# The conformer stage woven into the delta rule, with h in device memory, in a two-layer hybrid encoder

### What is the reference?

```python
D_MODEL, BATCH, SEQ, DEPTH = 1024, 8, 4096, 2      # DN_HEADS 4, dk = dv = 128, CHUNK 64
...
def gated_delta_chunked(q, k, v, g, beta):
    ...
    diff = g[..., :, None] - g[..., None, :]
    decay = jnp.where(incl, jnp.exp(jnp.where(incl, diff, 0.0)), 0.0)

    k_beta = k * beta[..., None]
    lmat = jnp.where(strict, jnp.einsum('bhncd,bhnsd->bhncs', k_beta, k) * decay, 0.0)
    eye = jnp.eye(CHUNK, dtype=jnp.float32)
    rhs = jnp.concatenate([v * beta[..., None], k_beta * jnp.exp(g)[..., None]], axis=-1)
    sol = lax.linalg.triangular_solve(eye + lmat, rhs, left_side=True, lower=True,
                                      unit_diagonal=True)
    value, k_cum = sol[..., :dv], sol[..., dv:]

    attn = jnp.einsum('bhncd,bhnsd->bhncs', q, k) * decay
    ...
    def step(state, inp):
        val_n, kc_n, a_n, qd_n, kd_n, dl_n = inp
        v_new = val_n - jnp.einsum('bhcd,bhde->bhce', kc_n, state)
        o_n = jnp.einsum('bhcd,bhde->bhce', qd_n, state) + jnp.einsum('bhcs,bhse->bhce', a_n, v_new)
        state = state * dl_n[..., None, None] + jnp.einsum('bhcd,bhce->bhde', kd_n, v_new)
        return state, o_n

    ...
def hybrid_mixer(h, w_in, qkv_conv_w, a_log, dt_bias, dn_norm_w, w_dn_out,
                 cf_conv_w, cf_conv_b, cf_ln_w, cf_ln_b, w_cf_out, gate_b, w_out):
    bsz, seq, _ = h.shape
    ...
    proj = h @ w_in
    qkv, z_a, a_lg, b_lg, cf_val, cf_glu, z_b, gate_lg = jnp.split(proj, pts, axis=-1)

    qkv = jax.nn.silu(depthwise_conv_centred(qkv, qkv_conv_w))
    q = qkv[..., :DN_QK].astype(jnp.float32).reshape(bsz, seq, DN_HEADS, DN_DK)
    k = qkv[..., DN_QK:2 * DN_QK].astype(jnp.float32).reshape(bsz, seq, DN_HEADS, DN_DK)
    v = qkv[..., 2 * DN_QK:].astype(jnp.float32).reshape(bsz, seq, DN_HEADS, DN_DV)
    q = l2_normalize(q)
    k = l2_normalize(k)
    a_lg = a_lg.astype(jnp.float32).reshape(bsz, seq, N_DIR, DN_HEADS)
    g = -jnp.exp(a_log.astype(jnp.float32)) * jax.nn.softplus(a_lg + dt_bias.astype(jnp.float32))
    beta = jax.nn.sigmoid(b_lg.astype(jnp.float32).reshape(bsz, seq, N_DIR, DN_HEADS))
    o_fwd = gated_delta_chunked(q, k, v, g[:, :, 0], beta[:, :, 0])
    flip = lambda t: jnp.flip(t, axis=1)
    o_bwd = flip(gated_delta_chunked(flip(q), flip(k), flip(v), flip(g[:, :, 1]), flip(beta[:, :, 1])))
    o = o_fwd + o_bwd
    o = o * lax.rsqrt(jnp.mean(o * o, axis=-1, keepdims=True) + EPS) * dn_norm_w.astype(jnp.float32)
    o = o * jax.nn.silu(z_a.astype(jnp.float32).reshape(bsz, seq, DN_HEADS, DN_DV))
    y_a = o.reshape(bsz, seq, DN_V).astype(h.dtype) @ w_dn_out

    u = cf_val * jax.nn.sigmoid(cf_glu)
    u = depthwise_conv_centred(u, cf_conv_w) + cf_conv_b
    u = jax.nn.silu(layer_norm(u, cf_ln_w, cf_ln_b))
    y_b = (u * jax.nn.silu(z_b)) @ w_cf_out

    gate = jax.nn.sigmoid(gate_lg + gate_b).reshape(bsz, seq, N_BRANCH, D_MODEL)
    y = gate[:, :, 0] * y_a + gate[:, :, 1] * y_b
    return y @ w_out


def reference(x, norm_w, w_in, qkv_conv_w, a_log, dt_bias, dn_norm_w, w_dn_out,
              cf_conv_w, cf_conv_b, cf_ln_w, cf_ln_b, w_cf_out, gate_b, w_out, final_norm_w):
    for l in range(DEPTH):
        h = rms_norm(x, norm_w[l])
        x = x + hybrid_mixer(h, w_in[l], qkv_conv_w[l], a_log[l], dt_bias[l], dn_norm_w[l],
                             w_dn_out[l], cf_conv_w[l], cf_conv_b[l], cf_ln_w[l], cf_ln_b[l],
                             w_cf_out[l], gate_b[l], w_out[l])
    return rms_norm(x, final_norm_w)
```

### What does the change do?

The conformer stage is no longer a stage: it returns its pieces as threads, and the delta stage weaves them into the same queues. Its 96 projections (gate, value and z, for tiles of 512 tokens) become units, one every quarter of an iteration, in three passes over the tokens; gate and z units are issued in two halves of four products. They use two accumulator banks (6 and 7), which `take` hands from one user to the next; the normalisation of the delta rule's output shares bank 7. SiLU of z becomes z (1 + tanh(z/2)) with the factor 0.5 moved into the weight of the later product. The block-diagonal weights of the wide convolution are built in 32 pieces instead of 4. h is kept in device memory: written in the first stage of layer 0 and in the merge stage for layer 1, and loaded by tiles of 512 tokens in every stage that projects. The four chains of the preparation (two directions, even and odd chunks) are placed a quarter of a step apart from one another. Several buffers of the delta stage are merged.

```diff
+    K.hS = [scr("hS%d" % i, [DM, L], BF16) for i in range(2)]
...
-    K.hT = K.sb(es, "hT", [128, 8, L], BF16)
...
-def proj(K, wb, col0, t0, ps):
-    for c in range(8):
-        r = K.nc.tensor.matmul(ps[:, 0:TW], wb[:, c, col0:col0 + 128], K.hT[:, c, t0:t0 + TW], start=(c == 0), stop=(c == 7))
+def proj(K, wb, col0, h, ps, c0=0, c1=8):
+
+    for c in range(c0, c1):
+        r = K.nc.tensor.matmul(ps[:, 0:TW], wb[:, c, col0:col0 + 128], h[:, c, :], start=(c == 0), stop=(c == 7))
     return r
+
+
+def rows_of_h(K, l, tt):
+    return K.hS[l % 2][:, tt * TW:(tt + 1) * TW].rearrange("(c p) t -> p c t", p=128)
...
+    K.AB = K.sb(es, "AB", [128, NT, 16])
     tok = [K.sb(es, "tok%d" % i, [128, 4, 128], BF16) for i in range(3)]
     rk = K.sb(es, "rkP", [128, 2, 16])
+    hs = [K.sb(es, "hsP%d" % i, [128, 8, TW], BF16) for i in range(3)]
...
-        conf_weights(K, l)
...
+            K.pe.wait_ge(("hT", l, 4 * tt + 3) if l == 0 else ("hP", l, tt))
...
-            proj(K, wof(c), (c % 4) * 128, tt * TW, K.ps[n % 2]).then_inc(*K.tick("s_pe_proj", ("proj", l, n)))
+            proj(K, wof(c), (c % 4) * 128, hs[tt % 3], K.ps[n % 2]).then_inc(*K.tick("s_pe_proj", ("proj", l, n)))
...
+    def sp_h():
+        for tt in range(NTT):
+            if l == 0:
+                yield nplace(4 * tt + 3) + 14
+                K.sp.wait_ge(("hT", l, 4 * tt + 3))
+                nc.sync.dma_start(out=rows_of_h(K, l, tt), in_=hs[tt % 3][:]).then_inc(*K.landed("d_h%d" % (tt % 3), ("hst", l, tt)))
+                K.outs.append(("hst", l, tt))
+            else:
+                yield (tt - 1) * 12 * S - 10
+                if tt >= 3:
+                    K.sp.wait_ge(("proj", l, 12 * (tt - 2) - 1))
+                    K.sp.wait_ge(("abP", l, tt - 3))
+                nc.sync.dma_start(out=hs[tt % 3][:], in_=rows_of_h(K, l, tt)).then_inc(*K.landed("d_h%d" % (tt % 3), ("hP", l, tt)))
+
...
+def take(K, bank, until):
+
+    if bank in K.held:
+        K.pe.wait_ge(K.held[bank])
+    K.held[bank] = until
...
-    sza = [K.sb(es, "sza%d" % i, [128, TW], BF16) for i in range(3)]
+    hs = [K.sb(es, "hsD%d" % i, [128, 8, TW], BF16) for i in range(2)]
+    wf = [K.sb(es, "wfil%d" % i, [128, 8, 512], BF16) for i in range(2)]
     th = [K.sb(es, "th%d" % i, [128, TW], BF16) for i in range(2)]
+    sza = [K.sb(es, "sza%d" % i, [128, TW], BF16) for i in range(2)]
     u = [K.sb(es, "u%d" % i, [128, L + 32], BF16) for i in range(2)]
-    uo = K.sb(es, "uo", [128, L], BF16)
-    uTs = [K.sb(es, "uT%d" % i, [128, 32, NB + 1], BF16) for i in range(2)]
+    uT = K.sb(es, "uT", [128, 32, NB + 1], BF16)
     vT = K.sb(es, "vT", [128, 32, NB], BF16)
+    uo = [K.sb(es, "uo%d" % i, [128, L // 4], BF16) for i in range(2)]
     tp = K.sb(es, "tp", [128, 32, 64], BF16)
-    bd = [K.sb(es, "bd%d" % i, [128, 32, 2, 128], BF16) for i in range(2)]
+    bd = [K.sb(es, "bd%d" % i, [128, 4, 2, 128], BF16) for i in range(2)]
...
-    N = 4 * NTT
-    S = 10
-
+    v = nc.vector
+
+    passes = [[('g', 0), ('v', 0), ('z', 0), ('z', 1)], [('g', 1), ('v', 1), ('z', 2), ('z', 3)], [('g', 2), ('v', 2), ('g', 3), ('v', 3)]]
+    units = [(kind, c, tt, i, q) for q, kinds in enumerate(passes) for tt in range(NTT) for i, (kind, c) in enumerate(kinds)]
+    number = {(kind, c, tt): n for n, (kind, c, tt, i, q) in enumerate(units)}
+    acts = {n: j for j, n in enumerate(n for n, x in enumerate(units) if x[0] != 'v')}
+    zs = {n: j for j, n in enumerate(n for n, x in enumerate(units) if x[0] == 'z')}
+    K.zst = lambda c, tt: ("zst", l, zs[number[('z', c, tt)]])
+
+    def U(n):
+        return 10 * n - 20
+
+
+
+    start, first = [], []
+    for cc in range(4):
+        begin = U(4 * NTT * min(cc + 1, 3)) + 6
+        if cc:
+            begin = max(begin, first[-1] + 150)
+        start.append(begin)
+        first.append(20 * math.ceil((begin + 16) / 20))
+
+    def T(cc, k):
+        return first[cc] + 20 * k
 
     def pool():
...
+        for q in range(3 * NTT):
+            yield U(4 * q) - 14
+            if q >= 2:
+                K.sp.wait_ge(("fu", l, 4 * (q - 1) - 1))
+            nc.sync.dma_start(out=hs[q % 2][:], in_=rows_of_h(K, l, q % NTT)).then_inc(*K.landed("d_h%d" % (q % 2), ("hD", l, q)))
+
+    def pe_units():
+        for n, (kind, c, tt, i, q) in enumerate(units):
+            yield U(n)
+            h = hs[(n // 4) % 2]
+            K.pe.wait_ge(("hD", l, n // 4))
+            K.pe.wait_ge(("wf", l, q, 3))
+            if kind == 'v':
+                take(K, 7, ("u", l, n))
+                proj(K, wf[q % 2], i * 128, h, K.ps[7]).then_inc(*K.tick("s_pe_fill", ("fu", l, n)))
+            else:
+                take(K, 6, ("th", l, n) if kind == 'g' else ("sza", l, n))
+                proj(K, wf[q % 2], i * 128, h, K.ps[6], 0, 4)
+                yield U(n) + 5
+                proj(K, wf[q % 2], i * 128, h, K.ps[6], 4, 8).then_inc(*K.tick("s_pe_fill", ("fu", l, n)))
...
+        for n, (kind, c, tt, i, q) in enumerate(units):
+            if kind == 'v':
+                continue
+            j = acts[n]
+            yield U(n) + 7.5
+            K.act.wait_ge(("fu", l, n))
+            if j >= 2:
+                K.act.wait_ge(("thfree", l, j - 2))
+            nc.scalar.activation(th[j % 2][:], K.ps[6][:, 0:TW], AF.Tanh, scale=0.5).then_inc(*K.tick("s_act_th", ("th", l, n)))
...
+    def dve_units():
+        for n, (kind, c, tt, i, q) in enumerate(units):
+            if kind == 'g':
+                continue
+            if kind == 'v':
+                yield U(n) + 4.5
+                if n == 1:
+                    for b in u:
+                        v.memset(b[:, 0:16], 0.0)
+                        v.memset(b[:, L + 16:], 0.0)
+                    v.memset(bd[0][:], 0.0)
+                    v.memset(bd[1][:], 0.0).then_inc(*K.tick("s_dve_fset", ("u0", l)))
+                if c >= 2 and tt == 0:
+                    K.dve.wait_ge(("ut", l, c - 2, 3))
+                K.dve.wait_ge(("th", l, n - 1))
+                K.dve.wait_ge(("fu", l, n))
+                v.scalar_tensor_tensor(u[c % 2][:, 16 + tt * TW:16 + (tt + 1) * TW], th[acts[n - 1] % 2][:], 1.0, K.ps[7][:, 0:TW], ALU.add, ALU.mult).then_inc(*K.tick("s_dve_u", ("u", l, n)))
+                K.same(("thfree", l, acts[n - 1]), ("u", l, n))
+            else:
+                yield U(n) + 9.5
+                K.dve.wait_ge(("th", l, n))
+                if zs[n] >= 2:
+                    K.dve.wait_ge(("zst", l, zs[n] - 2))
+                v.scalar_tensor_tensor(sza[zs[n] % 2][:], th[acts[n] % 2][:], 1.0, K.ps[6][:, 0:TW], ALU.add, ALU.mult).then_inc(*K.tick("s_dve_u", ("sza", l, n)))
+                K.same(("thfree", l, acts[n]), ("sza", l, n))
...
+                yield start[cc] + 3 * k
...
+                    K.dve.wait_ge(("u", l, number[('v', cc, NTT - 1)]))
+                    if cc >= 1:
+                        K.dve.wait_ge(("cvP", l, cc * 8 - 1))
+                v.transpose(uT[:, :, b0:b1].rearrange("p c b -> p b c"), u[cc % 2][:, 32 * b0:32 * b1].rearrange("p (b f) -> p b f", f=32)).then_inc(*K.tick("s_dve_ut", ("ut", l, cc, k)))
...
             for k in range(8):
-                yield cplace(cc, k) + 1.5 * NTT
+                n = cc * 8 + k
+                yield T(cc, k)
                 K.pe.wait_ge(("ut", l, cc, 3))
...
+                K.pe.wait_ge(("bd", l, n))
+                take(K, 7, ("vt", l, n))
...
-                    o = K.ps[4 + i % 2][:, q * 128:q * 128 + NB]
-                    nc.tensor.matmul(o, bd[cc % 2][:, c, 1, :], uTs[cc % 2][:, c, 0:NB], start=True, stop=False)
-                    r = nc.tensor.matmul(o, bd[cc % 2][:, c, 0, :], uTs[cc % 2][:, c, 1:NB + 1], start=False, stop=True)
-                r.then_inc(*K.tick("s_pe_cv", ("cvP", l, cc, k)))
+                    o = K.ps[7][:, q * 128:q * 128 + NB]
+                    nc.tensor.matmul(o, bd[n % 2][:, q, 1, :], uT[:, c, 0:NB], start=True, stop=False)
+                    r = nc.tensor.matmul(o, bd[n % 2][:, q, 0, :], uT[:, c, 1:NB + 1], start=False, stop=True)
+                r.then_inc(*K.tick("s_pe_cv", ("cvP", l, n)))
...
+                n = cc * 4 + k
+                yield T(cc, 7) + 5 + 2.5 * k
+                K.dve.wait_ge(("vt", l, cc * 8 + 7))
+                if n >= 2:
+                    K.dve.wait_ge(("ucst", l, n - 2))
+                v.transpose(uo[n % 2][:].rearrange("p (b c) -> p b c", c=32), vT[:, :, k * nb:(k + 1) * nb].rearrange("p c b -> p b c")).then_inc(*K.tick("s_dve_uc", ("uc", l, n)))
...
+    return dict(pe=[pe_units(), pe_cv()], act=[act_th()], dve=[dve_units(), dve_bd(), dve_ut(), dve_vt()], pool=[pool(), pool_tp()], sp=[sp_h(), sp_za(), sp_uc()])
...
-    weave(pe_za(), pe_vg(), pe_cv())
-    weave(act_za(), act_th())
-    weave(dve_u(), dve_bd(), dve_ut(), dve_vt())
-    weave(sp_za(), sp())
...
-    Kt, Qt, Ktok, Vt = ring("cKt", 2), ring("cQt", 4), ring("cKk", 2), ring("cVt", 4)
```

(79 more changed lines are left out.)

212 lines of the change are left out of this document (78 added, 134 removed).

### Where does the old version spend its time?

The page is one execution under the profiler, slowest core; times in us unless marked ns, Lnnn a source line. Parts: engine busy times, 40 slices in busy tenths (PEclk is TensorE's granted clock), DMA queues, the critical chain, the costliest instruction groups (busy, mean ns, idle before and its releaser), DMA issues.

```text
span 3907.9 us, 81880 instructions; the slowest of 8 cores (3866.0 to 3907.9 us)
## 1 busy us (share of the span) xinstructions
PE 3108.6 (80%) x27110; PEld 1743.5 (45%) x27110; DVE 1997.3 (51%) x3339; ACT 1559.3 (40%) x3440; POOL 1253.4 (32%) x1454
## 2 busy tenths in 40 slices
PE   3999687777777559999959997867777774799998
PEld 2444243555555424444424543335555553244443
DVE  2444594676666523444423336936766664244443
ACT  4332112566666423333321121126666664333432
POOL 1343100444576621111112330004446676112221
PEclk9999798999999879999979998989999996899999
DMA  6342311433444392222142123033344444712222
GB/s 114 93 109 69 47 33 65 123 110 115 121 125 115 84 125 71 71 71 81 67 87 55 55 69 41 29 99 110 110 118 119 124 117 99 99 70 76 81 71 97
DMA packets 487838, 345.63 MB, mean 88 GB/s; under 512 B 300112, under 2 KB 431754, under 8 KB 486410
## 3 DMA queue, kind: packets, MB, share of 16 engines
q1 hardware_dynamic: 417514, 304.69, 26.5%
q0 software_dynamic: 69920, 35.72, 7.8%
HBM read 233.03 MB, written 109.45 MB: 88 GB/s over the span
## 4 chain that ended last, share of the span: by engine, by line
PE 57%; ACT 13%; issue 10%; DVE 9%; POOL 5%; DMA 3%; ACTq 0%; SPq 0%; DVEq 0%; POOLq 0%
PE ps L290 28%; PE ps L1562 6%; ACT cZX_u L1165 6%; PE ps L383 5%; PE ps L1486 3%; PE ps L1492 3%; PE ps L1078 2%; ACT cD_u L1156 2%; ACT ojunk_u L1192 2%; POOL cKG_u L1274 1%; PE ps L1088 1%; ACT cSb_u L1179 1%; DVE uo_u L880 1%; DVE cT_u L1212 1%; POOL cDs_u L1269 1%
## 5 line engine op out<-in xcount | busy, mean ns | idle before, releaser
L1165 ACT CAST cZX_u<-ps 128x512 bf16<-128x512 f32 x768 | 449.2, 625 | 395.3 <-PE ps L1092 394.9
L1221 DVE TENSOR_TENSOR cW_u<-ps,MW_u 128x256 bf16<-128x256 f32 x896 | 357.8, 424 | 334.3 <-PE ps L1078 327.4
L290 PE MATMUL ps<-hT_u,wg_u 128*128 128x512 bf16 x2048 | 473.5, 384 | 22.0 <-ACT gth_u L1503 22.0
L1522 POOL TENSOR_TENSOR yT_u<-gth_u 128x512 bf16<-128x512 bf16 x128 | 153.6, 1200 | 806.3 <-DVE gth_u L1512 806.3
L1078 PE MATMUL ps<-cZX_u,cT_u 128*128 128x64 bf16 x3072 | 208.7, 192 | 227.1 <-ACT cZX_u L1165 220.1
L290 PE MATMUL ps<-hT_u,wqkv_u 128*128 128x512 bf16 x1536 | 368.9, 386 | 15.7 <-DMA wqkv_u<-w_in 15.7
L1512 DVE SCALAR_TENSOR_TENSOR gth_u<-gth_u,ps 128x512 bf16<-128x512 bf16 x256 | 175.7, 686 | 399.3 <-ACT gth_u L1503 211.9
L1269 POOL TENSOR_TENSOR cDs_u<-cD_u,TAB_u 128x512 bf16<-128x512 bf16 x128 | 131.7, 1039 | 604.2 <-ACT cD_u L1156 603.8
L290 PEld LDWEIGHTS ps<-hT_u,wg_u 128*128 128x128 bf16 x2048 | 201.9, 99 | 272.3 <-issue 39.8
L1090 PE MATMUL ps<-cZX_u,cW_u 128*128 128x64 bf16 x3072 | 271.3, 194 | 0.0
L1078 PEld LDWEIGHTS ps<-cZX_u,cT_u 128*128 128x128 bf16 x3072 | 141.6, 97 | 279.6 <-issue 271.4
(11 more groups left out here) (238 smaller groups left out, 6283.9 us busy)
## 6 DMA issues: line engine op xcount, KB each, us to landing
cZX_u<-ZX_u SPq DMA_DIRECT2D x128, 256.0 KB, 3.2
xb_u<-x SPq DMA_DIRECT2D x32, 512.0 KB, 4.8
cKt_u<-KtS SPq DMA_DIRECT2D x128, 128.0 KB, 3.1
cQt_u<-QtS SPq DMA_DIRECT2D x128, 128.0 KB, 3.3
cKk_u<-KS SPq DMA_DIRECT2D x128, 128.0 KB, 3.0
cVt_u<-VS SPq DMA_DIRECT2D x128, 128.0 KB, 3.0
xt_u<-x SPq DMA_DIRECT2D x32, 512.0 KB, 3.4
xs<-xt_u SPq DMA_DIRECT2D x32, 512.0 KB, 2.6
```

Source lines behind the costliest of these rows:

```text
L290: r = K.nc.tensor.matmul(ps[:, 0:TW], wb[:, c, col0:col0 + 128], K.hT[:, c, t0:t0 + TW], start=(c == 0), stop=(c == 7))
L1165: m = s_.copy(both(zx, s, dr), ps[:].rearrange("p (w n s) -> p w n s", w=2, s=s))
L1221: v.tensor_tensor(dst, ps[:, 0:256].rearrange("p (h n s) -> p h n s", h=4, s=s), bc_mid(m3, 4), ALU.mult).then_inc(*K.tick("s_dve_prep%d" ...
```

### How fast was the old version?

| | |
|---|---|
| time, median of 3 runs | 3912.14 us (3906.53 to 3974.52) |
| the profiled execution | 3909.44 us, span of its slowest core 3907.9 us |
| spans of the 8 cores | 3866.0 to 3907.9 us |
| TensorE busy | 3108.6 us (80%) |
| VectorE busy | 1997.3 us (51%) |
| ScalarE busy | 1559.3 us (40%) |
| GpSimd busy | 1253.4 us (32%) |
| chain that ended last | TensorE 57%, ScalarE 13%, issue 10%, VectorE 9% |

### Faster or slower?

New time over old: 1.0235, so slower.

| | before | changed |
|---|---|---|
| median of all runs | 3943.33 us | 4001.98 us |
| lowest run | 3906.53 us | 3999.55 us |
| profiled execution, slowest core | 3907.9 us | 4002.4 us |
| mean granted TensorE clock of that core | 0.934 | 0.898 |

The changed kernel is slower: the ratio is 1.0235, with a 95% interval of 1.0205 to 1.0265. The medians hold executions in which one die ran at a lower clock; the ratio leaves those out. The forecast was 3695 us, within 3550 to 3850.

A forecast was written before the change was run, and what follows sets the result against it. The prediction took TensorE's and VectorE's summed work as a floor near 690 us a layer, with losses making 825, 100 less than before. 3912 - 200 gave about 3710 us, leaned down to 3695, within 3550 to 3850.

The forecast's parts named there:

- 100 us less in each layer: Conformer stage and delta rule together: 825 us a layer once woven, against some 925 us before.
- the sums of the forecast: Woven stage: summed busy time a layer, 685 us on TensorE and 632 us on VectorE, floor near 690 us.
- 825 us for the woven stage: Woven stage, per layer: 540 us for 24 iterations, 170 for the last eight, 70 for transposes, 45 for start and drain.
- the transposes cost 70 us a layer: Wide convolution in the woven stage: sixteen transposes of 4.7 us and sixteen of 1.9 us stop VectorE, 70 us a layer.
- an iteration with four units takes 22.5 us, for 24 iterations: Woven stage: four projection units of 1.7 us lift the steady iteration from 18.4 to 22.5 us, 540 us for 24.
- start and drain: Beginning and end of the woven stage: 45 us a layer.
- 10 us for h, which the barriers give back: Loads and stores of h: 10 us on the whole for waits at stage starts, about what two barriers give back.
- The strongest way to the other side: Woven stage: in-order TensorE and VectorE queues block each other, iteration 28 us, layer 950, kernel 3960; slower had chance 0.07.

### Why was the prediction wrong?

The forecast was 3695 us: 100 us less in each layer for the conformer work woven into the delta rule's gaps, and nothing net for keeping h in memory. The kernel took 4002 us against 3908, slower by 2.35%.

**The main cause: the conformer work hid almost nothing.** As a stage of its own it took 256 us a layer (946.7 us from the tables to the merge stage, less 690.7 of the delta rule). Woven in, the projections added 130 us and the wide convolution 134: with nothing woven in (constants stored in place of the conformer's outputs) the stage took 711.3 us, with the projections alone 841.7, with both 975.7. That is 264 us for what had taken 256. Both engines had the room: TensorE was busy 674 us of 975 and VectorE 653, close to the sums of the forecast (685 and 632). Two things in the runs show why it was of little use. First, the separate stage had overlap of its own: in 250 us TensorE was busy 198 us, for the most part with its projections, and VectorE 169 us, for the most part with its transposes. In the delta rule each was paid for separately. Second, the four preparation chains go from engine to engine in short steps through in-order queues. Four transposes of 4.7 us, 18.9 us of VectorE, made the iteration 18.2 us longer; moved half an iteration apart in the first half (the 16 iterations before the outputs are normalised) they made two iterations longer by 18.1 us together. TensorE's wait for VectorE's masks was 24 us of a layer with the projections alone and 100 us with the convolution as well. The projections did better: 64 of them, 116 us of TensorE, made the first half 65 us longer. The Trainium skill, in Perfetto Trace Analysis, section "Optimizing Scalar/DVE Operations", says that breaking up instructions may let work complete sooner where VectorE is not saturated but causes bubbles on other engines. VectorE was busy 67% here. Moving whole transposes apart was not enough; splitting one was not tried.

**Two smaller things made it a loss.** The quarter-step places of the chains cost 44 and 40 us in the two woven stages: with the old places these were 15 and 21 us shorter than the stages that they replace, the woven work cost 229 us instead of 264 in layer 0, and the kernel took 3937 us (its first stage was 20 us longer on two cores in that run, for an unknown reason). 41 us of the kernel go back to one order in one queue: at the new places GpSimd's normalisation stood ahead of the scaled decay of one chain, VectorE waited for that decay, and TensorE for VectorE. Moving the normalisation behind it by one unit of place gave 3961 us. With nothing woven in, the places cost 28 us in the second half of a layer and gave back 16 in the first. And h in device memory cost 39 us in the two merge stages and 7 in the first stages. Half of the 39 was the load of 1 MB ahead of the one that LayerNorm waits for; with it behind, tiles took 71.6 us again and the kernel 3991 us. The cause of the other half stays open.

Point by point. The forecast had 825 us for the woven stage and it took 975.7. The 151 us between them come apart by the runs with work taken out:

- **The convolution, the term that failed most: "the transposes cost 70 us a layer".** The whole convolution cost 134 us, 64 more: 59 in the first half (412.8 us against 354.2 without it) and 77 in the second (448.4 against 371.2), less 2 at start and end. A row of large transposes cost its full length in the first half (18 us); the small ones, the convolution's products and the copies of the weights came on top. The copies were not priced at all: 11 us of VectorE a layer before, 56 after.
- **The projections: "an iteration with four units takes 22.5 us, for 24 iterations", 4.1 over the bare 18.4.** That is 98 us, and they cost 130. It was right in the first half, where intervals with projections alone were 22.1 to 22.5 us, and wrong in the second: there a bare iteration took 22.0 us already, and with projections alone 27.1 to 30.4.
- **The delta rule by itself.** Without these two terms the forecast leaves 657 us for it; with nothing woven in it took 711, 54 more. 31 of them are the second half, in which eight of sixteen iterations were counted at 18.4 us and which the new places slowed (348.2 us, and 323.1 in the kernel before). 29 are start and drain: 45 us in the forecast, 74 with nothing woven in, 72 in the kernel before; the first half took 5 less than counted; the forecast read the end of the stage before 18 us too early. (It counted 32 iterations where the trace has 31 intervals, so some 20 us may be counted with either.) With all the work the start and drain were 114 us, 98 to the first state update and 16 at the end: TensorE's first unit stood at the head of the queue and waited 47 us for weights that the old kernel had in part loaded a stage earlier, and the delta rule's first product started at 471 us instead of 436.
- The places of the chains were left without a price. They cost 84 us in the two woven stages and decided whether these came out shorter or longer than before.
- "10 us for h, which the barriers give back": it was 46 us. The step looked at the share of the DMA engines that is busy; half of the cost in the merge stages came from which load stood ahead of which in one queue.
- The strongest way to the other side was queues that hold each other up, an iteration of 28 us with the woven work in it and a layer of 950 us. This is what happened: the 31 intervals took 27.8 us on the mean, transposes included, and the stage 976 us. The forecast knew the mechanism, and gave 7% to any slower kernel.

### What carries over to other kernels?

Before weaving a stage into another one's gaps, count what the stage already overlaps within itself, and price its long instructions (here 4.7 us) at their full length wherever the host works in short steps through in-order queues; busy sums that fit say only that it isn't impossible. Take the iteration to fill from each phase of the host by itself, since here the phase that also normalises took 22 us an iteration before and 27 to 30 with projections in it. After any change of places, look in the waits for a new pair of engines, and in the queue of the one waited for at what now stands ahead: one unit of place was worth 41 us here.

### What did the hardware show that was not expected?

The copies that build the block weights (32x256, bf16, both sides in on-chip memory) have two speeds. All copies of the changed kernel:

```profile
L892 DVE COPY bd_u<-tp_u x256: 204/223/1039, 667.2 to 3342.5; 32x256 bf16<-32x256 bf16 x128
```

The columns are shortest, median and longest in ns. By the starts and lengths in the trace, 147 of the 256 copies overlap none of GpSimd's products and sums of two tensors (TENSOR_TENSOR) and take 217 ns on the mean; the 109 that do take 742 ns. VectorE's operations that read an accumulator bank show nothing of it (the product that makes the silu of z took 681 ns beside GpSimd and 680 ns without it). The Trainium skill's page SBUF — State Buffer, section "SBUF: two separate sides", says that VectorE in its two-port mode and GpSimd take turns on one pair of ports, each for a whole instruction; the trace agrees, as the longest copy (1039 ns) is the shortest (204 ns) plus most of a GpSimd operation of 1.04 us, though it does not show in which mode the copies ran. In the old conformer stage, where GpSimd was all but idle (6.8 us of 250), the larger copies took 654 to 879 ns and 11 us in all; put between GpSimd's work they became 128 copies and 56 us a layer.

TensorE's granted clock was lower where it waited more: 0.95 of 2.4 GHz on the mean in the first half of the woven stage, where it was busy 81% of the time, and 0.82 in the second, where it was busy 65%. A mean of 0.82 lies between the two levels of 2.4 and 1.2 GHz, so part of that stretch ran at the lower one. With the old places the second half had 0.86 (busy 69%), and with nothing woven in and the old places 0.91 (busy 72%). The lower clock adds to the waits in turn, and no run separates the two. An estimate of its size: the four groups of products of the inverse were busy 510 us in the woven stage and 485 in the delta stage before, for the same work, so some 24 us of the layer if all of it was waited for.
